# A new order of steps in a two-layer hybrid mixer with cross attention

### What is the reference?

```python
# x: (1, 256, 1024) f32, two layers
for l in range(2):
    x = x + hybrid_mixer(rmsnorm(x), ...)            # three branches, below
    x = x + memory_cross_attention(rmsnorm(x), rmsnorm(mem), w_q, w_kv, w_o)
    h = rmsnorm(x)
    x = x + (swiglu(h, ...) if l == 0 else moe_swiglu(h, ...))   # 8 experts, top 2
return rmsnorm(x)

def hybrid_mixer(h, ...):
    da_q, da_k, da_v, sb_q, sb_k, sb_v, gd_q, gd_k, gd_v, gd_z, gd_a, gd_b, gates = split(h @ w_in)
    o_a = diff_attention(da_q, da_k, da_v)     # (softmax1 - lam * softmax2) @ v per 128 queries, then rmsnorm
    o_b = stick_breaking_attention(sb_q, sb_k, sb_v)
    o_c = gated_deltanet(gd_q, ..., gd_z, gd_a, gd_b)  # conv, decay, inverse of (I + L) per 64-chunk, scan
    g_a, g_b, g_c = split(sigmoid(gates), 3)
    return (g_a * (o_a @ w_br_a) + g_b * (o_b @ w_br_b) + g_c * (o_c @ w_br_c)) @ w_out

def memory_cross_attention(h, mem_n, w_q, w_kv, w_o):
    p = softmax(q @ k.T)                       # 4 heads, 256 queries (2 blocks of 128), 256 memory rows
    return (p @ v) @ w_o
```

### Which lines change?

The list of steps is reordered; `x_pT` on VectorE gets a name of its own, `x_sm`, and so a place of its own, between the halves of `x_v`. One half of `gd_z` goes ahead of `da_pT0`; `sub_2` goes ahead of `da_pv1` and `inv_init` ahead of one more gate half, with two gate halves between `sub_1` and `da_pT1`. Later halves move up by one. `norm_mem_T` goes ahead of `out0`, and one half of `x_v` ahead of the cross scores. `sb_q` halves stand between `gd_tk2` and `gd_gate`.

```diff
-cvs_v ab_T da_q*1 gates da_k*4 gd_tok sb_q*1 gd_tk2 gd_gate gd_sq sb_q*2 gd_dec sb_q*1 sb_k*1 gd_scl sb_k*3 gd_T1 gd_scl2 da_v*1
-gd_T2 da_v*1 da_T da_v*1 gd_LA1 da_v*1 gd_LA2 sb_v*1 da_sc0 sb_v*2 da_sm0 sb_v*1 da_pT0 gd_z*1 da_pv0 gd_z*1 da_sc1 sub_0 gd_z*1
-da_sm1 gd_z*1 gate_a0*1 sub_1 gate_a0*1 da_pT1 gate_a0*1 da_pv1 da_norm gate_a0*1 da_nm2 sub_2 gate_a1*1 inv_init da_out gate_a1*1
-zero0 inv_u gate_a1*1 inv_m0 zero1 gate_a1*1 z_gate inv_t0 br_a.0*1 zero2 inv_m1 br_a.0*1 inv_t1 br_a.1*1 zero3 inv_m2 br_a.1*1
-inv_t2 gate_b0*1 sb_sc0 scan1 zero4 gate_b0*1 sb_lg0 scan2 gate_b0*1 sb_ex0 gate_b0*1 sb_pT0 scan3 sb_pv0 zero5 gate_b1*1 sb_sc1
-scan4 gate_b1*1 gd_norm gate_b1*1 gd_nm2 sb_lg1 gate_b1*1 gate_c0*2 gd_out gate_c0*2 gate_c1*2 sb_ex1 gate_c1*2 sb_pT1 br_c.0*1 sb_pv1 br_c.0*1
-br_c.1*2 norm_mem br_b.0*2 br_b.1*2 out0*2 norm_mem_T out0*2 out1*4
-norm_x x_k*3 norm_x_T x_k*1 x_q*4 x_sc0 x_sc1 x_v*4 x_pT0 x_pT1 x_pv0 x_pv1 x_o.0*2 x_o.1*2
+cvs_v ab_T da_q*1 gates da_k*4 gd_tok sb_q*1 gd_tk2 sb_q*1 gd_gate gd_sq sb_q*1 gd_dec sb_q*1 sb_k*1 gd_scl sb_k*3 gd_T1 gd_scl2 da_v*1
+gd_T2 da_v*1 da_T da_v*1 gd_LA1 da_v*1 gd_LA2 sb_v*1 da_sc0 sb_v*2 da_sm0 sb_v*1 gd_z*1 da_pT0 gd_z*1 da_pv0 gd_z*1 da_sc1 sub_0 gd_z*1
+da_sm1 gate_a0*1 sub_1 gate_a0*2 da_pT1 sub_2 gate_a0*1 da_pv1 da_norm gate_a1*1 da_nm2 inv_init gate_a1*1 da_out gate_a1*1
+zero0 inv_u gate_a1*1 inv_m0 zero1 br_a.0*1 z_gate inv_t0 br_a.0*1 zero2 inv_m1 br_a.1*1 inv_t1 br_a.1*1 zero3 inv_m2 gate_b0*1
+inv_t2 gate_b0*1 sb_sc0 scan1 zero4 gate_b0*1 sb_lg0 scan2 gate_b0*1 sb_ex0 gate_b1*1 sb_pT0 scan3 sb_pv0 zero5 gate_b1*1 sb_sc1
+scan4 gate_b1*1 gd_norm gate_b1*1 gd_nm2 sb_lg1 gate_c0*2 gd_out gate_c0*2 gate_c1*2 sb_ex1 gate_c1*2 sb_pT1 br_c.0*1 sb_pv1 br_c.0*1
+br_c.1*2 norm_mem br_b.0*2 br_b.1*2 norm_mem_T out0*4 out1*4
+norm_x x_k*3 norm_x_T x_k*1 x_q*4 x_v*1 x_sc0 x_sc1 x_v*1 x_sm0 x_v*1 x_sm1 x_v*1 x_pT0 x_pT1 x_pv0 x_pv1 x_o.0*2 x_o.1*2
@@ (VectorE's part of the steps)
-                    elif s[:4] == "x_pT":
+                    elif s[:4] == "x_sm":
                         i = int(s[-1])
                         own = slice(4 * i, 4 * i + 4)
                         dve.wait_ge(sem("x_exp"), NB * layer + i + 1)
```

### Where does the old version spend its time?

How to read it: one execution, slowest core, us unless ns; L and a number is a source line. 1 busy time by engine, 2 the same in 40 slices (tenths; PEclk the granted TensorE clock), 3 DMA queues, 4 the chain that set the end, 5 groups by cost and what they waited for, 6 DMA issues and landing times.

```text
span 1987.1 us, 27565 instructions
## 1 busy us (share of the span) xinstructions
PE 1912.1 (96%) x10719; PEld 1655.7 (83%) x10719; DVE 1477.9 (74%) x1251; ACT 1214.2 (61%) x1053; POOL 61.7 (3%) x71
## 2 busy tenths in 40 slices
PE   8998999999999999999899999999999999999997
PEld 8888998878879888998788888887888878888875
DVE  6767577354437857577478888888888888898887
ACT  5554464443334544555377777877777777877774
POOL 1010000000000010000010000000000000000100
PEclk9999999999999999999999999999999999999999
DMA  7456965465514553456489999999999999999995
GB/s 257 149 135 216 317 192 181 159 213 185 184 64 150 169 156 112 127 159 201 160 300 394 359 389 383 364 389 352 394 368 374 386 356 392 362 386 376 367 394 199
DMA packets 241267, 535.07 MB, mean 269 GB/s; under 512 B 10964, under 2 KB 33976, under 8 KB 240808
## 3 DMA queue, kind: packets, MB, share of 16 engines
q1 hardware_dynamic: 232224, 502.31, 71.5%
q10 hardware_dynamic: 5944, 22.82, 3.3%
q0 software_dynamic: 3024, 8.89, 1.8%
HBM read 526.50 MB, written 22.15 MB: 276 GB/s over the span
## 4 chain that ended last, share of the span: by engine, by line
PE 80%; DVE 10%; issue 5%; ACT 3%; DMA 1%; POOL 1%; DVEq 0%; ACTq 0%; POOLq 0%; SPq 0%
PE psum L498 25%; PE psum L500 24%; PE psum L499 24%; PE psum L489 4%; DVE work_r L1439 3%; PE psum L486 3%; DVE work L1439 2%; ACT work_r L1048 2%; ACT work L1045 1%; DMA work<-in_w_gate_exp_dram 1%; POOL pow_out L1016 1%; DVE work L1511 1%; DVE work L1461 0%; DVE inv_part L1439 0%; DVE work L1852 0%
## 5 line engine op out<-in xcount | busy, mean ns | idle before, releaser
L1439 DVE TENSOR_TENSOR work_r<-work,work_r 128x2048 fp32r<-128x2048 f32 (+1 forms) x569 | 1080.5, 1914 | 320.0 <-ACT work_r L1048 318.3
L1048 ACT ACTIVATE work_r<-work 128x2048 fp32r<-128x2048 f32 (+1 forms) x573 | 919.3, 1612 | 354.7 <-PE psum L500 281.1
L498 PE MATMUL psum<-work_r,work_r 128*128 128x512 f32 (+1 forms) x2920 | 1044.8, 358 | 26.6 <-DVE work_r L1439 15.1
L500 PE MATMUL psum<-work_r,work_r 128*128 128x512 f32 (+1 forms) x2920 | 1030.3, 353 | 0.0
L499 PE MATMUL psum<-work_r,work_r 128*128 128x512 f32 (+1 forms) x2920 | 1029.2, 352 | 0.0
L498 PEld LDWEIGHTS psum<-work_r,work_r 128*128 128x128 f32 x2920 | 553.3, 190 | 108.3 <-DVE work_r L1439 21.2
L500 PEld LDWEIGHTS psum<-work_r,work_r 128*128 128x128 f32 x2920 | 552.8, 189 | 76.3
L499 PEld LDWEIGHTS psum<-work_r,work_r 128*128 128x128 f32 x2920 | 553.8, 190 | 70.9
L1048 ACT ACTIVATE work<-psum 128x1024 f32<-128x1024 f32 (+2 forms) x65 | 58.4, 917 | 98.7 <-PE psum L500 42.9
L489 PE MATMUL psum<-const,work 128*128 128x128 f32 x732 | 99.1, 275 | 20.1 <-DVE work L1439 10.0
L1048 ACT ACTIVATE work_r<-psum 128x512 fp32r<-128x512 f32 (+1 forms) x100 | 69.2, 700 | 78.8 <-PE psum L489 65.3
(11 more groups left out here) (138 smaller groups left out, 518.0 us busy)
## 6 DMA issues: line engine op xcount, KB each, us to landing
work<-in_w_gate_exp_dram SPq DMA_DIRECT2D x112, 1024.0 KB, 7.4
work<-in_w_up_exp_dram SPq DMA_DIRECT2D x112, 1024.0 KB, 8.0
work<-in_w_down_exp_dram SPq DMA_DIRECT2D x112, 1024.0 KB, 7.1
work<-in_w_in_dram SPq DMA_DIRECT2D x128, 512.0 KB, 4.5
work<-in_w_gate_dense_dram SPq DMA_DIRECT2D x22, 512.0 KB, 4.0
work<-in_w_up_dense_dram SPq DMA_DIRECT2D x22, 512.0 KB, 5.0
work<-in_w_down_dense_dram SPq DMA_DIRECT2D x11, 1024.0 KB, 5.0
token_rows<-const_dram ACTq DMA_DIRECT2D x3, 3072.0 KB, 16.7
```

Source lines behind the costliest of these rows:

```text
L498: nc.tensor.matmul(o, a[0], b[0], start=first, stop=False, skip_group_check=not check)
L500: return nc.tensor.matmul(o, a[1], b[0], start=False, stop=last, skip_group_check=not check)
L1048: return nc.scalar.activation(o, i, ACT.Copy)
L1439: return v.tensor_tensor(o, a, b, op)
```

### How long did it take before?

| what | value |
|---|---|
| median of 3 runs | 1990.94 us (1987.32 to 1991.64) |
| the profiled execution: time, span | 1988.74 us, 1987.1 us |
| TensorE (PE) busy | 1912.1 us, 96% |
| VectorE (DVE) busy | 1477.9 us, 74% |
| ScalarE (ACT) busy | 1214.2 us, 61% |
| GpSimd (POOL) busy | 61.7 us, 3% |
| DMA, mean over the span | 269 GB/s |
| granted TensorE clock, mean | 0.994 |

### What was expected?

TensorE, busy nearly throughout mixer and cross attention, was taken as the bound, so only its idle time could be earned. 3.5 + 2.2 + 2.7 = 8.4 us, less 1 for new waits: 1990.9 - 7.4 = 1983.5 us, range 1978.5 to 1988.5.

### Did it help?

Run time stayed within half a per cent, down by 0.35%.

The kernel after takes 1981.72 us (median of six runs, 1979.05 to 1984.07), the kernel before 1988.37 us (median of six, 1986.58 to 1991.64): 6.65 us less, ratio 0.9965 with a 95% interval of 0.9954 to 0.9975. The profiled execution after is the fastest of its six (1979.05 us, span 1977.4), so the two traces lie further apart than the medians; what follows compares stretches of them, not spans.

What follows compares the result with a forecast made beforehand.

Steps and rivals of the forecast that it cites:

- The first: Cross scores' wait for ScalarE's copy of the queries, covered by half of x_v: 2.2 us gained over both layers.
- The second: Cross transposes' wait for VectorE's scaled probabilities, with scaling placed between two x_v halves: 2.7 us gained over both layers.
- the prediction's premise: Mixer and cross attention: TensorE is busy nearly throughout, so the change earns only what TensorE idles there.
- the 1.75 us wait ahead of the first differential transposes: First differential transposes wait for the probabilities; a 2.8 us half of gd_z fills this, 3.5 us gained over both layers.
- the large idle place: 2.8 and 2.9 us in 176:192, paced by VectorE: the wait moves from inv_u to da_out, its sum hardly changed.
- the ten steps of substitution part 2: Steps of at least 0.24 us each, moved from behind the normalization to the stretch ahead of it.
- The 4.8 us that it feared: 2.4 us of substitution ahead of da_pv1 delays normalization and transposes in both layers; part of ending at 1995 us (slower: 0.06).
- waits of 4 us later on: Later sections, one filler half shorter, add some 4 us each at sb_lg1 and out0; part of ending at 1995 us.

### Why was the prediction right, and where its steps were not?

The forecast was 1983.5 us, 7.4 us less than the 1990.9 us known then; measured were 1981.72 us against 1988.37 us, 6.65 us less (0.9965, 0.9954 to 0.9975).

**The main cause is the cross attention.** With its new order alone the kernel took 1983.71 us, ratio 0.9974 (0.9963 to 0.9985), which is three quarters of the whole gain. One half of `x_v` hides ScalarE's copy of the queries (a wait of 1.11 us a layer, gone), and the scaling of the probabilities between two halves of `x_v` cuts the wait ahead of the transposes from 1.35 to 0.57 us. The prediction's terms were 2.2 and 2.7 us. The first is right. The second was mis-sized: it took all of 1.35 us a layer where 0.8 went, 1.6 us over both layers instead of 2.7. The whole of the cross part, as the trace has it, is 2.5 us a layer, 4.9 us. That this is just what the two terms add up to is luck: the waits that went make 3.8 us, and the rest is overlap of matmuls that each wait had cost besides. So the prediction's premise, that the change can earn only what TensorE idles, was a little too narrow: the starts of such matmuls lie 0.12 us apart without a wait and 1.40 us apart across the wait of 1.11 us.

**The half of gd_z pays only together with the halves behind it.** The prediction counted the 1.75 us wait ahead of the first differential transposes as a gain in both layers, 3.5 us. The wait is gone. But what sets the start of the block inversion is VectorE, with one wait of 1.55 us for GpSimd in its chain: from the second score block to there it takes 35.4 us in both layers before, and its own steps take as long after, with eight halves in the stretch in either kernel. With the half moved alone, without the halves behind it moving up, seven are left there. In the layer where the clock held, the stretch then took 34.3 us, 1.1 us less, just what the half costs ahead of it beyond the wait that it fills (2.9 - 1.75 us): nothing is gained. The kernel even became slower, 1993.51 us, ratio 1.0015 (1.0003 to 1.0027), with a new wait of 2.32 us at the second transposes; in its trace, 4.2 us go to places at half clock, behind this wait in layer 0 and behind the one ahead of the inversion in both layers. In the kernel after, where the later halves move up with it, the way from the rotated keys to the inversion gained 0.5 and 0.2 us. Without the loss of the next paragraph that would be 1.7 and 2.1 us, close to the 1.75 us a layer of the prediction.

**The step that failed: the large idle place was counted by its sum.** The prediction said that this place would move from the inversion to the differential output with its sum hardly changed, and so put its cost at nothing. The sum did stay near (2.8 + 2.9 us before, 5.0 us after). But in one piece it was followed by half clock: the granted clock of 170:200 is 1.00 before and 0.89 after, that is 2.4 GHz and for a part of it 1.2 GHz, the eight transposes there take 1.97 instead of 1.09 us, and the inversion starts 1.2 us (layer 0) and 1.9 us (layer 1) later than VectorE allows, 3.1 us in all. The clock can fall behind a wait of 2.8 us too, as it did in layer 1 of the kernel before; there the second wait, ahead of the inversion, took the delay up (1.60 us instead of 2.89), and the inversion still started 35.4 us behind the scores. With the 5.0 us filled by 20 idle matmuls the clock stayed at 1.00, the 35.4 us came back, and the kernel took 1976.0 us (0.9934, 0.9918 to 0.9950), 5.7 us less than the kernel after; 3.1 us of these are this place's, and the other 2.6 us were not isolated. With substitution part 2 put back behind the normalization, so that the place is two again, it took 1978.69 us (0.9946, 0.9933 to 0.9959). The Trainium skill ("TensorE: Matmul & The Clock Gate", section "HAM oscillation — how this bites in real kernels") tells of a kernel in which TensorE's wait for a DMA brings its clock down, so that the work behind it starts cold. The traces agree for the wait of 5.0 us, here one for VectorE: the clock fell behind it in both layers.

One reading of the prediction was off without changing the sum: it took the ten steps of substitution part 2 for at least 0.24 us each, the figure of a step of part 1. They take 0.17 to 0.22 us, 2.2 us together, and the normalized output is ready 2.3 us later in the stretch. The 4.8 us that it feared from this did not come, as VectorE's chain ends as early as before, and neither did waits of 4 us later on: the longest between the inversion and the cross attention are 1.2 and 0.7 us.

**Terms that the sum didn't have.** The moved half of `sb_q` hides a wait of 1.21 us at the decay gates and shortens its stretch from 35.4 to 34.0 us a layer. With that alone the kernel took 1987.55 us, ratio 0.9996 (0.9985 to 1.0008), so how much reaches the end is open. Small waits behind the inversion shrank too: 0.26 us at `out0`, where `norm_mem_T` fills a wait on the merged sum but another of 1.23 us comes two halves later, and 0.27, 0.09 and 0.18 us at three others.

The traces of before and after add up so (us; a half of 24 matmuls at 0.12 us is 2.9, and is taken off where the kernel after has one more done or one less to do):

| stretch | before, layers 0 and 1 | after | gained |
|---|---|---|---|
| first delta-rule transposes to wait on rotated keys | 35.4, 35.4 | 34.0, 34.0 | 1.5, 1.5 |
| from there to start of inversion | 72.0, 72.0 | 74.3, 74.7, less 2.9 | 0.5, 0.2 |
| start of inversion to x_o | 193.0, 193.0 | 187.1, 186.8, plus 2.9 | 3.1, 3.4 |

Of the last row 2.5 us a layer are the cross attention's. The rows sum to 10.1 us; 0.6 us at the start of the kernel (0.5 us of it within the first 17 us, at a clock of 1.00 in both) and 1.2 us at that of layer 1 (clock at half for longer in this execution) were lost again, which leaves the 8.25 us by which the router starts earlier. So the forecast's total came out in part by luck, through errors that offset each other: of the 3.5 us for `gd_z` 0.7 are left once the clock has taken its 3.1, while `sb_q` (2.9 us in the trace) and the later waits (some 1.5 us) stood at nothing.

### What carries over to other kernels?

Where another engine paces a stretch, filler work for TensorE is worth something only by where it ends up relative to that stretch: count the halves in it, before and after, instead of adding up the waits that vanish. Compare idle places by their pieces as well as by their sum; two of 2.8 us cost less than one of 5.0 us here, as a second wait can take up what the clock loses behind the first, and behind a single one nothing does. A wait costs more than its idle time in the records where it also breaks the overlap of matmuls (1.28 us for one of 1.11). A step that moves from behind a handover to ahead of it delays the handover even when the engine's total is unchanged.

### What did the runs show of the hardware?

TensorE's granted clock fell behind some waits and not behind others of the same length. Behind a wait of 2.83 us it stayed at 1.00 in layer 0 of the kernel before; behind one of 2.85 us in layer 1 the same eight transposes took 1.97 us; behind 5.0 us it fell in both layers. With the half of `gd_z` moved alone, the same wait of 2.32 us brought it down in layer 0 and not in layer 1. In seventeen executions of the kernel before, those with a mean clock of 0.994 or more took 1985.9 to 1988.1 us, those at 0.992 took 1988.8 to 1995.1 us, and the two at 0.993 lie at 1988.3 and 1993.2 us: much of the scatter of one kernel goes with where the clock falls, and a change of a few us has to be read against that. A float32 product of 128 columns makes two records of 0.11 us each, so that idle matmuls have to be counted by records.
